# Fewer keys in the attention items with steps of 16: only those up to the end of the query chunk

## The edit

For kind 4 and chunk c only the first 32(c+1) keys of each class (32, 64, 96, 128) take part: the scores' weights have that many columns and write that many partitions, the exponential and the mask work on those partitions, and the value matmuls contract over them. The keys left out are those behind the end of the query chunk, which the mask set to zero. The numbers of instructions, of moving columns and of elements per partition stay the same; so do all other kinds.

```diff
@@ -280,6 +280,10 @@
         items = [(c, j, k) for c in range(4) for j in range(4) for k in range(5) if not (c == 0 and k == 3)]
         NI = len(items)
 
+        def keys(c, kind):
+
+            return 32 * (c + 1) if kind == 4 else 128
+
         def s_specs(c, j, a, kind):
             rows = slice(a * 64, (a + 1) * 64)
             out = []
@@ -297,7 +301,7 @@
                                 128 * r, 128 * r + 128))
             else:
                 for r in range(16):
-                    out.append((KT[rows, j, r:S:16], QT[rows, j, 512 * c + r:512 * (c + 1):16], 32 * r, 32 * r + 32))
+                    out.append((KT[rows, j, r:512 * (c + 1):16], QT[rows, j, 512 * c + r:512 * (c + 1):16], 32 * r, 32 * r + 32))
             return out
 
         def pv_specs(c, j, a, kind, pt, bN, bD):
@@ -317,9 +321,10 @@
                     mm.append((bank(bN, r, 512, r0, r1)[:, ::4], V2[:, 4 * ck + r, h, :], Pt[pt][:, a, 128 * r:128 * r + 128], "N"))
                     mm.append((bank(bD, r, 512, r0, r1)[:, ::4], ones64, Pt[pt][:, a, 128 * r:128 * r + 128], "D"))
             else:
+                nk = keys(c, kind)
                 for r in range(16):
-                    mm.append((bank(bN, r, 512, r0, r1)[:, ::16], V3[:, r, h, :], Pt[pt][:, a, 32 * r:32 * r + 32], "N"))
-                    mm.append((bank(bD, r, 512, r0, r1)[:, ::16], ones64, Pt[pt][:, a, 32 * r:32 * r + 32], "D"))
+                    mm.append((bank(bN, r, 512, r0, r1)[:, ::16], V3[0:nk, r, h, :], Pt[pt][0:nk, a, 32 * r:32 * r + 32], "N"))
+                    mm.append((bank(bD, r, 512, r0, r1)[:, ::16], ones64[0:nk, :], Pt[pt][0:nk, a, 32 * r:32 * r + 32], "D"))
             return mm
 
         block = st.enter_context(nc.Block())
@@ -619,7 +624,7 @@
                 for idx in range(len(sp[0])):
                     for a in range(2):
                         (lh, rh, lo, hi) = sp[a][idx]
-                        ins = pe.matmul(bank(sb_ + a, lo, hi), lhsT=lh, rhs=rh, start=True, stop=True)
+                        ins = pe.matmul(bank(sb_ + a, lo, hi, 0, keys(c, kind)), lhsT=lh, rhs=rh, start=True, stop=True)
                 ins.then_inc(sem("t_s"), 1)
 
 
@@ -883,7 +888,8 @@
                 act.wait_ge(sem("t_s"), i + 1)
                 if i >= 5:
                     act.wait_ge(sem("t_pv"), i - 4)
-                act.activation(out=Pt[pt], in_=view(ps[:, sb_ * 512:sb_ * 512 + 1], [[512, 2], [1, 512]]), func=AF.Exp,
+                nk = keys(items[i][0], items[i][2])
+                act.activation(out=Pt[pt][0:nk], in_=view(ps[0:nk, sb_ * 512:sb_ * 512 + 1], [[512, 2], [1, 512]]), func=AF.Exp,
                                scale=0.125).then_inc(sem("a_e"), 1)
 
             def att_recip(i):
@@ -1162,8 +1168,8 @@
                 c, j, kind = items[i]
                 pt = i % 5
                 if kind == 4:
-                    mview = view(TRI_LE[:, 32 * c:32 * c + 1], [[0, 2], [0, 16], [1, 32]])
-                    pv = Pt[pt].rearrange("p a (r i) -> p a r i", r=16)
+                    mview = view(TRI_LE[0:keys(c, kind), 32 * c:32 * c + 1], [[0, 2], [0, 16], [1, 32]])
+                    pv = Pt[pt][0:keys(c, kind)].rearrange("p a (r i) -> p a r i", r=16)
                 else:
                     mview = view((TRI_LE if kind in (0, 2) else TRI_GE)[:, 0:1], [[0, 2], [0, 4], [1, 128]])
                     pv = Pt[pt].rearrange("p a (u q) -> p a u q", u=4)
```

## The program it belongs to

```python
DILATED_PATTERNS = ((128, 1), (512, 4), (2048, 16))   # (window, dilation)
...
    def to_blocks(t):       # L = S // dilation, blk = window // dilation = 128
        t = t.reshape(B, H, L, dilation, Dh).transpose(0, 1, 3, 2, 4)
...
    scores = jnp.einsum('bhrnqd,bhrnkd->bhrnqk', qb, kc, preferred_element_type=jnp.float32)
...
    dist = qi + blk - ki
    valid = ((dist >= 0) & (dist <= blk))[None] & (blk_idx * blk + ki[None] - blk >= 0)
    scores = jnp.where(valid, scores, NEG_INF)
    m = jnp.max(scores, axis=-1, keepdims=True)
    p = jnp.exp(scores - m)
    denom = jnp.sum(p, axis=-1, keepdims=True)
    out = jnp.einsum('bhrnqk,bhrnkd->bhrnqd', p, vc.astype(jnp.float32)) / denom
    lse = (m + jnp.log(denom))[..., 0]
...
    outs, lses = zip(*[dilated_attention(qh, kh, vh, w, d) for (w, d) in DILATED_PATTERNS])
    wts = jax.nn.softmax(jnp.stack(lses, axis=0), axis=0)
    att = jnp.einsum('pbhs,pbhsd->bhsd', wts, jnp.stack(outs, axis=0))
```

## Where the time went without the edit

| | |
|---|---|
| time, median of 3 (lowest to highest) | 517.85 us (516.7 to 519.38) |
| profiled execution: its own time | 517.62 us |
| its span, on the core shown | 516.1 us (all cores 509.9 to 516.1) |
| TensorE matmul / weight load busy | 406.8 us (79%) / 221.0 us (43%) |
| VectorE / ScalarE / GpSimd busy | 368.8 us (71%) / 358.7 us (70%) / 59.5 us (12%) |
| score matmuls, all kinds (x984) | 51.6 us busy |
| value matmuls, all kinds (x1784) | 73.9 us busy |
| exponentials (x76), masks (x76) | 75.3 us, mean 1017 ns; 67.4 us, mean 918 ns |

### Profiler output for the unedited kernel

One profiled execution on the slowest core, in us unless ns is written; L12 is line 12 of the kernel. 1 busy time (PEld: TensorE's weight loads), 2 busy tenths in 40 slices (PEclk: granted clock), 3 DMA queues, 4 the chain that ended last, 5 costly groups with the idle time before them and its releaser, 6 DMA issues.

```text
span 516.1 us, 11744 instructions; the slowest of 8 cores (509.9 to 516.1 us)
## 1 busy us (share of the span) xinstructions
PE 406.8 (79%) x4244; PEld 221.0 (43%) x4244; DVE 368.8 (71%) x509; ACT 358.7 (70%) x558; POOL 59.5 (12%) x76
## 2 busy tenths in 40 slices
PE   0025789868788985988898795488999999997994
PEld 0025334333333332433343333366777777643441
DVE  1486756496587798988899563796777778467676
ACT  3111398969878977767868868786788878655552
POOL 1021000000000000000000000043342544400000
PEclk9999999979979997999999876688999999998999
DMA  8999952050020291203620027055000000356885
GB/s 235 333 312 223 205 133 81 0 164 1 8 75 3 85 165 37 81 1 83 161 43 3 0 65 262 1 79 89 4 3 3 4 3 4 125 173 184 302 314 210
DMA packets 15784, 54.95 MB, mean 106 GB/s; under 512 B 1648, under 2 KB 3824, under 8 KB 14064
## 3 DMA queue, kind: packets, MB, share of 16 engines
q1 hardware_dynamic: 12960, 45.81, 27.7%
q0 software_dynamic: 2768, 8.39, 10.1%
HBM read 52.10 MB, written 10.49 MB: 121 GB/s over the span
## 4 chain that ended last, share of the span: by engine, by line
PE 40%; ACT 19%; DVE 17%; issue 11%; DMA 11%; POOL 1%; SPq 1%; DVEq 1%; ACTq 0%; POOLq 0%
DMA big<-x 11%; PE ps L654 10%; PE ps L692 9%; PE ps L622 7%; PE ps L530 5%; PE ps L511 4%; DVE big L1077 3%; PE ps L525 2%; ACT L776 2%; DVE big L1107 2%; ACT big L886 2%; DVE big L1109 2%; ACT big L776 2%; DVE big L1073 2%; ACT big L712 2%
## 5 line engine op out<-in xcount | busy, mean ns | idle before, releaser
L530 PE MATMUL ps<-big 128*128 128x512 bf16 x384 | 91.6, 389 | 9.3 <-DVE big L1109 9.2
L886 ACT ACTIVATE big<-ps 128x1024 bf16<-128x1024 f32 x76 | 75.3, 1017 | 13.2 <-PE ps L622 12.5
L1171 DVE TENSOR_TENSOR big<-big 128x1024 bf16<-128x1024 bf16 x76 | 67.4, 918 | 23.4 <-ACT big L886 22.6
L654 PE MATMUL ps<-big 128*64 128x32 bf16 (+2 forms) x1784 | 73.9, 245 | 1.9 <-issue 1.5
L511 PE MATMUL ps<-big 128*128 128x512 bf16 x256 | 65.2, 411 | 9.7 <-DVE big L1109 5.4
L622 PE MATMUL ps<-big 64*128 64x32 bf16 (+1 forms) x984 | 51.6, 251 | 14.0 <-ACT big L886 10.3
L530 PEld LDWEIGHTS ps<-big 128*128 128x128 bf16 x384 | 37.2, 100 | 54.5 <-issue 16.1
L692 PE MATMUL ps<-big 128*128 128x512 bf16 x256 | 57.7, 387 | 3.5 <-DVE big L1225 3.5
L654 PEld LDWEIGHTS ps<-big 128*64 128x64 bf16 x1784 | 53.3, 124 | 13.6 <-issue 10.0
L511 PEld LDWEIGHTS ps<-big 128*128 128x128 bf16 x256 | 25.2, 104 | 55.8 <-issue 34.1
L622 PEld LDWEIGHTS ps<-big 64*128 64x128 bf16 x984 | 35.4, 136 | 31.1 <-issue 30.4
(11 more groups left out here) (118 smaller groups left out, 626.0 us busy)
## 6 DMA issues: line engine op xcount, KB each, us to landing
big<-x SPq DMA_DIRECT2D x32, 512.0 KB, 6.6
big<-w_ada SPq DMA_DIRECT2D x8, 1024.0 KB, 19.9
out<-big SPq DMA_DIRECT2D x15, 512.0 KB, 3.4
big<-w_att POOLq DMA_DIRECT2D x4, 1024.0 KB, 14.2
big<-w_ada SPq DMA_DIRECT2D x8, 512.0 KB, 4.5
big<-vscr SPq DMA_DIRECT2D x2, 2048.0 KB, 10.2
big<-w_lru POOLq DMA_DIRECT2D x8, 256.0 KB, 28.0
vscr<-big SPq DMA_DIRECT2D x1, 2048.0 KB, 12.2
```

The source lines that it names most:

```text
L530: ins = pe.matmul(o, lhsT=hT[:, kc, i * 128:(i + 1) * 128], rhs=W_[:, kc, :], start=(kc == 0), stop=(kc == 7))
L654: ins = pe.matmul(of, lhsT=lh, rhs=rh, start=fresh[what, a], stop=False, skip_group_check=True)
L886: act.activation(out=Pt[pt], in_=view(ps[:, sb_ * 512:sb_ * 512 + 1], [[512, 2], [1, 512]]), func=AF.Exp, scale=0.125).then_inc(sem("a_e"), 1)
L1171: dve.tensor_tensor(out=pv, in0=pv, in1=mview, op=ALU.mult).then_inc(sem("v_p"), 1)
```

## On the chip

The kernel now needs 4.5% more time.

The changed kernel takes 541.34 us (median, 540.42 to 542.54) against 518.25 us before on the same chips: ratio 1.0449, 95% interval 1.0414 to 1.0484, thus 23 us slower.

A forecast was written before the change was run, and what follows sets the result against it. TensorE was taken to set the pace; narrower score loads save 1.65, 0.83 and 2.5 us in the second, third and first chunks, the first counted half: 3.7 us, cut to 2.4, giving 515.5 us, range 511.5 to 520.5.

The forecast's parts named there:

- a line through two groups: Kind-4 score weight loads: 32 matmuls at 36.9 ns, eight at 70 ns, give 25.8 ns for 128 weight columns.
- The strongest way to the other side: Score loads under 128 columns cost twice per column: second chunk gains nothing, third loses 1.7 us; about 521 us; slower 0.21.
- 2 us for changing between tile shapes: Whole kernel: cost of changing tile shapes, 2 us, counted within the slower case of about 521 us.
- its cut to two thirds: Score weight loads: part is already hidden, so about two thirds of the 3.7 us saving, 2.4 us, remains.

The follow-up runs named there:

- The step series: Kernel before with only the scores narrowed, keys in the first three chunks 1, 2, 4 and 8 elements apart for the four head pairs: 525.39 us.

## Review

### Why the prediction was wrong: the narrow weight load became dearer, not cheaper

**The main cause.** The weights of these scores are keys that lie 16 elements (32 bytes) apart. With all 128 columns, 32 such matmuls take 1.18 to 1.20 us, 37 ns each. With 64 columns they take 2.04 us, with 96 columns 3.00 us, 64 and 94 ns each. As many columns of neighbouring keys take 1.07 us, so the two together do it: 64 or 96 columns instead of 128, and a wide step (at 96 columns a step of 2 elements took 1.09 us, of 4 1.56, of 8 2.95). With 32 columns nothing was lost (1.12 us). With the scores alone narrowed in the kernel before, it took 537.34 us against 517.87 us, and the second and third chunk alone grew by 19.4 of those 19.5 us. With only the scores put back to 128 columns, the changed kernel fell from 541.34 to 521.26 us. What inside the load makes this price was not measured.

**The step that failed.** The prediction took the price of a weight load to fall with its columns. It drew a line through two groups at 128 columns (32 and 128 moving columns) and read from it 25.8 ns for the load of 128 columns, so 12.9 ns for 64: a saving of 1.65 us in the second chunk and 0.83 us in the third. It called the two groups equally strided, and they are not: the group of eight belongs to dilation 4, with keys and queries 4 elements apart, the group of 32 to dilation 16. No row of the kernel before had a load of fewer than 128 columns with these keys; the line had never been measured in the direction in which it was used. In its place came a loss of 3.4 us (4 items of 0.86) and of 7.2 us (4 of 1.80). The slope measured among the narrow loads, from 35 ns at 32 columns to 94 ns at 96, is 0.92 ns a column; at 128 columns even the whole spacing, 37 ns, is 0.29 ns a column. With neighbouring keys there is no such slope (1.05, 1.07 and 1.07 us for 32, 64 and 96 columns), so the saving per column that the line gave appeared in neither case. The row that seemed nearest, value matmuls with 64 weight columns at 17.8 ns each, loads neighbouring elements and was no model for keys with a step.

**The term that was missing.** A long score item also costs what follows it, and the prediction had no term for the clock. In the changed kernel the granted clock is 1.00 during an item of 96 columns, in which TensorE's weight loads are busy for 2.95 of 3.00 us, and 0.65 in the 4.9 us behind it, where ten value matmuls take 0.89 us instead of 0.56. Over the second and third chunk this made 11.5 of 22.2 us. The long items themselves do not go with the clock (64 columns: 2.03 us at 0.78, 2.04 us at 1.00), so they are not long because of its fall. With all 128 keys put back in the third chunk alone, that chunk was back at 30.51 us and clock 1.00 (before: 30.52 us and 1.00), while the second, still narrow, stayed at 38.61 us and 0.81. The clock is lost where the long items are, though not behind each of them, and was back in the fourth chunk, where the items have 128 columns. Why it falls while TensorE stays busy stays open.

**What was right.** TensorE was the engine to look at: it set the pace there, and fewer partitions took nothing from the exponential (1000 to 1019 ns on 32, 64 and 96 partitions, 1017 ns before on 128). In the stretch used, fewer rows left the value matmuls' spacing as it was (1.13 us for 64). The strongest way to the other side was named, a load under 128 columns at twice the price per column, with 521 us; the direction was right, but its price was 0.40 ns a column (twice 25.8 ns over 128) where the narrow loads showed 0.92, and it had no term for the clock. Its 2 us for changing between tile shapes came from no row, and no run shows them. Even its 521 us lay above the upper end of the range, 520.5 us.

**Even the cheap case gains almost nothing here.** With narrow loads of neighbouring keys the score items did shorten, from 1.20 to 1.07 us, yet the kernel took 521.07 us, level with the 521.26 us of the same kernel with all 128 columns 16 elements apart. In the third chunk the shorter items gave 0.26 us (30.86 instead of 31.12 us), where the prediction counted 0.83, or 0.55 with its cut to two thirds. The step changed too, from 16 elements to 1, and no run has 128 neighbouring columns with 32 moving ones, so even this gain cannot be put down to fewer columns.

**The small rest.** The prediction counted the fewer partitions and rows of exponential, mask and value matmuls at nothing. With the scores back at 128 columns the changed kernel was still slower than before by 0.41 to 0.93%. The value matmuls alone on fewer rows made it 0.10 to 0.53% slower, with the granted clock at 0.63 to 0.92 from 340 to 350 us on the eight cores where the kernel before has 0.84 to 0.99. So part of the rest is theirs, by the clock in the first chunk. Exponential and mask on fewer partitions have a share too: with the scores at 128 columns the third chunk took 31.05 to 31.12 us on the eight cores at a clock of 1.00, against 30.47 to 30.83 with the values alone on fewer rows. There GpSimd's squares for the norm took 1696 ns instead of 1242, and TensorE waited 1.08 us for them instead of 0.3. Which of the two it is, and how it slows GpSimd, stays open.

The Trainium skill, "TensorE: Matmul & The Clock Gate", section "Weight-path perf modes — Fast Weight Load (FWL) and DoubleRow", says that fast weight load is on only at 128 weights. With a step of 16 the runs fit that: 37 ns at 128 columns, 94 ns at 96; no trace shows whether it was on. With neighbouring keys nothing of it shows: 33 ns at 64 and at 96 columns. The same page, section "LDWEIGHTS (loading the stationary operand)", gives P / 1.2 ns for P columns, an estimate of 80 ns for 96; with neighbours the spacing was 33 ns, with a step of 16 94 ns. The spacing is no test of one load, as the loads overlap: the records of those with neighbours last 133 ns on average. The Trainium skill, "SBUF — State Buffer", section "Door 1: The DMA port swizzle", says that SBUF has lines of 16 bytes and that each access that crosses to a new line pays a penalty. The step series at 96 columns fits this: hardly any growth from 16 to 32 bytes (2.95 and 3.00 us), half the price at 8 bytes (1.56 us), almost none at 4 bytes (1.09 us). At 128 columns and 32 bytes no such penalty shows (37 ns), so lines alone do not explain the price. That page asks for at least two accesses to a line for full bandwidth; at 8 bytes there are two, and 96 columns still took 1.56 us against 1.07 at 2 bytes.

### What to carry to other kernels

A load of fewer weight columns need not be a cheaper load: before cutting columns, look at the step between the weights, and if it is 8 bytes or more, measure one item at the new width first (here, at 32 bytes, 64 and 96 columns cost 1.7 and 2.5 times what 128 did). Read a price only inside the range that the rows span; a line through two groups at the same width says nothing of another width. Where items of loading alone stretch TensorE, look at the granted clock of what comes behind them: here that doubled the loss (22.2 us instead of 10.6). And when part of a change is taken back to find its price, compare with the kernel that differs in that part alone.

### What the runs showed of the hardware that was not expected

- Weight loads with a step of 32 bytes: 35, 64, 94 and 37 ns per matmul at 32, 64, 96 and 128 columns, each with 32 moving columns.
- At 96 columns 33, 34, 49, 92 and 94 ns for steps of 2, 4, 8, 16 and 32 bytes (the group's time divided by 32).
- The length of a score item did not go with the granted clock: 128 columns took 1.16 to 1.20 us at 0.50 and at 1.00, 64 columns 2.03 and 2.04 us at 0.78 and 1.00.
- TensorE's granted clock fell from 1.00 to 0.65 behind 3.00 us in which the engine was never idle.
- The mask, not on the path, took 1446 ns on average on 64 partitions and 688 and 746 ns on 96 and 32, against 822 ns on 128. With the scores back at 128 columns these were 927, 1026, 710 and 849 ns, so they do not go by partitions alone; no run looked into it.
